# A decoder layer's window projections ahead of its prefix, the convolution's taps inside it, and two running sums on VectorE

## The edit

The order of everything ahead of the output projection is new. Eight of the window's input slabs (the low-rank decay input and seven of the eight convolution slabs) are multiplied unsplit, block by block, as the conditioning weights arrive; the first shift vector is computed by VectorE as the scale is, and no longer by TensorE. One convolution slab and the queries, keys and gates follow, split by ScalarE and VectorE, with the scores. Only then comes the prefix. VectorE does the convolution's taps beside it, nine to a tile, all 31 of each channel group there and in order; the group norm's matmuls run between the tiles, and the values are projected after it. The two running sums of the prefix are added on VectorE, right behind the key product of the tile, and not on GpSimd. The tiles of the prefix have memory of their own, and PSUM banks are given by a fixed table. The channel mixer's work is the same.

```diff
...
+WHOLE = [("a", 0), ("ug", 0), ("uv", 0), ("ug", 1), ("uv", 1), ("ug", 2), ("uv", 2), ("ug", 3)]
+NW = len(WHOLE)
...
-STREAM = [("ada", KD), SLABS[0]] + [("ada", m) for k in range(1, KD) for m in (KD + k, k - 1)] + [SLABS[1], ("ada", KD - 1)]
...
+STREAM = []
+for _k in range(KD):
+    STREAM += [("ada", KD + _k), ("ada", _k)] + ([("whole", 2 * _k), ("whole", 2 * _k + 1)] if 2 * _k < NW else [])
+STREAM += SLABS[:2] + [("wk", 0)] + SLABS[2:6] + [("xt", 0), ("x", 0)] + SLABS[6:8] + [("xt", 1), ("x", 1), SLABS[8]]
 _ada = list(range(16, 40))
-for _s in range(2, len(SLABS)):
+for _i in range(2, NPRE):
+    STREAM += [("xt", _i), ("ada", _ada.pop(0)), ("x", _i), ("ada", _ada.pop(0))]
+STREAM += [SLABS[_s] for _s in range(SLAB["v", 0], SLAB["gate", 0])]
+for _s in range(SLAB["gate", 0], len(SLABS)):
     STREAM.append(SLABS[_s])
-    if _s % 2 and 5 <= _s < NPS:
-        STREAM += [("ada", m) for m in _ada[:2]]
-        _ada = _ada[2:]
     if SLABS[_s][0] == "down" and 1 <= SLABS[_s][1] <= 8:
...
+TAP_ORDER = [(_g, _k) for _g in range(4) for _k in range(TAPS)]
...
 
             nc.gpsimd.memset(la_sum[:, :], 0.0).then_inc(sem["la_sum"], 1)
             nc.gpsimd.memset(acck[:, :], 0.0).then_inc(sem["acck"], 1)
-            for n in range(NPRE):
-                if n < NPRE - 1:
-
-                    pool.wait_ge(sem["l_done"], n + 1)
-                    pool.wait_ge(sem["la_sum"], n + 1)
-                    nc.gpsimd.tensor_tensor(la_sum[:, :], la_sum[:, :], la[n % 2][:, :], ALU.add).then_inc(sem["la_sum"], 1)
-                else:
-                    round_hi(NPS)
-                    take_lo(NPS + 1)
-                    round_hi(NPS + 2)
-                pool.wait_ge(sem["kn_done"], n + 1)
-                pool.wait_ge(sem["acck"], n + 1)
-                nc.gpsimd.tensor_tensor(acck[:, :], acck[:, :], kn[n % 2][:, :], ALU.add).then_inc(sem["acck"], 1)
-                if 1 <= n < 3:
...
-            def shift1(m):
-
-                pe.wait_ge(*arrived(("ada", m)))
-                if m >= 4:
-                    pe.wait_ge(sem["shb_ready"], m - 3)
-                w = raw_of(("ada", m))[:, :].rearrange("p (k n) -> p k n", n=P)
-                for k in range(KD):
-                    last = mm(ps[m % 4][:, 0:P], w[:, k, :], c_b[:, k, :], start=(k == 0), stop=(k == KD - 1))
-                last.then_inc(sem["shift_done"], 1)
...
+            for k in range(KD):
+                pe.wait_ge(sem["sqw_done"], k + 1)
+                last = mm(ps[6][:, 0:W], ones[:, :], hx[:, k, :], start=(k == 0), stop=(k == KD - 1))
+            last.then_inc(sem["msw_done"], 1)
+
+
+            def block_of(j, k):
+                cols = mixed if WHOLE[j][0] == "a" else whole
+                w = plain[j][:, k * P:(k + 1) * P]
+                return mm(ps[j][:, 0:cols.stop - cols.start], w, hx[:, k, cols], start=(k == 0), stop=(k == KD - 1))
+
+            for k in range(KD):
+                pe.wait_ge(sem["h_masked"], k + 1)
+                for j in range(min(2 * k, NW)):
+                    ins = block_of(j, k)
+                    if k == KD - 1:
+                        ins.then_inc(sem["whole_done"], 1)
+                for j in range(2 * k, min(2 * k + 2, NW)):
+                    pe.wait_ge(*arrived(("whole", j)))
+                    for before in range(k + 1):
+                        block_of(j, before)
+
+            pe.wait_ge(sem["h_lo"], KD)
+            project(("uv", 3), whole, range(KD), halves)
...
-            def keys(n):
-
-                b = n % 2
-                dve.wait_ge(sem["e_done"], n + 1)
-                if n >= 2:
-                    dve.wait_ge(sem["acck"], n)
-                V.scalar_tensor_tensor(kn[b][:, :], kk[b][:, 0:256], v("valid", n), dec[b][:, :], ALU.mult, ALU.mult)\
-                    .then_inc(sem["kn_done"], 1)
-
...
+            def keys(n):
+
+                b = n % 2
+                dve.wait_ge(sem["e_done"], n + 1)
+                V.scalar_tensor_tensor(kn[b][:, :], kk[b][:, 0:256], v("valid", n), dec[b][:, :], ALU.mult, ALU.mult)\
+                    .then_inc(sem["kn_done"], 1)
+                if n < NPRE - 1:
+                    dve.wait_ge(sem["la_sum"], n + 1)
+                    V.tensor_tensor(la_sum[:, :], la_sum[:, :], la[b][:, :], ALU.add).then_inc(sem["la_sum"], 1)
+                dve.wait_ge(sem["kn_done"], n + 1)
+                dve.wait_ge(sem["acck"], n + 1)
+                V.tensor_tensor(acck[:, :], acck[:, :], kn[b][:, :], ALU.add).then_inc(sem["acck"], 1)
...
+            rest = len(TAP_ORDER) - tap_at[0]
+            for n in range(NPRE + 1):
+                here = min(9, len(TAP_ORDER) - tap_at[0])
+                if n < NPRE:
+                    b = n % 2
+                    dve.wait_ge(sem["a_done"], n + 1)
+                    dve.wait_ge(sem["rstd_pre"], n + 1)
+                    if n == 0:
+                        dve.wait_ge(sem["bias_ready"], 1)
+                    r = stat[:, NPRE + n:NPRE + n + 1]
+                    V.scalar_tensor_tensor(kk[b][:, 0:NKA], ps[4 + b][:, 0:NKA], r, bias[:, :], ALU.mult, ALU.add)\
+                        .then_inc(sem["kk_done"], 1)
+                    dve.wait_ge(sem["kk_done"], n + 1)
+                taps(min(2, here))
+                if n:
+                    keys(n - 1)
+                for _ in range(2):
+                    if left:
+                        mod_tile(left.pop(0))
+                taps(max(0, min(3, here - 2)))
+                if n in (5, 9, 12):
+                    group_scaled({5: 0, 9: 1, 12: 2}[n])
+                if n < NPRE:
+
+                    dve.wait_ge(sem["z_ln"], n + 1)
+                    V.scalar_tensor_tensor(la[b][:, :], ps[6][:, 0:256], 0.0, zt[:, :], ALU.min, ALU.subtract).then_inc(sem["la_done"], 1)
+                taps(max(0, here - 5))
+                if n >= NPRE - 3:
+                    through_split(("v", n - NPRE + 3))
+            block_sums(16, 24)
+            dve.wait_ge(sem["mod_sum"], KD + 1)
+            scaled(scale2[:, :], 32, 8, v("g2", 0, 8), "scale2_ready")
+            dve.wait_ge(sem["scale2_ready"], 1)
+            V.tensor_scalar(scale2_in[:, :], scale2[:, :], v("inside"), None, ALU.mult)
+            V.tensor_scalar(shift2_in[:, :], mod[:, 24:32], v("inside"), None, ALU.mult).then_inc(sem["scale2_ready"], 1)
+            group_scaled(3)
+            through_split(("v", 3))
+
...
```

More of the change, by code:

```diff
@@ new lines @@
+for _s in range(SLAB["gate", 0], len(SLABS)):
+    SLOT[SLABS[_s]] = (2, 3, 5, 4, 0, 1)[(_s - SLAB["gate", 0]) % 6]
+SLOT_FREE = {("q", 1): ("whole_done", 5), ("k", 0): ("whole_done", 6), ("k", 1): ("whole_done", 7), ("g", 0): ("whole_done", 8),
+             ("pw", 0): ("a_done", 13), ("pw", 1): ("a_done", 14), ("out", 2): ("b_done", 13), ("out", 3): ("b_done", 14)}
+for _s, _n in enumerate(SLABS):
+    _old = [_t for _t in range(_s) if SLOT[SLABS[_t]] == SLOT[_n]]
+    if _n not in SLOT_FREE and _old:
+        SLOT_FREE[_n] = ("slab_done", _old[-1] + 1)
@@ L136 @@
         HI[_s], LO[_s] = ("pool", "dve") if _n[0] == "gate" else ("act", "pool")
-    elif _n[0] == "out" and _n[1] in (3, 5, 7):
-        HI[_s], LO[_s] = "act", "dve"
-    elif _s >= NPS + 6:
+    elif _n[0] == "pw" or _n[0] == "out" and _n[1] not in (3, 5, 7):
         HI[_s], LO[_s] = "act", "pool"
     else:
[L142 to L151, removed]
+        HI[_s], LO[_s] = "act", "dve"
@@ L233, in view @@
             return v.rearrange("p (a t) -> p a t", **dims) if dims else v
[L235 to L250, removed]
+        wk = arena[:, place["v_tok"]:place["v_tok"] + KD * NKA].rearrange("p (k n) -> p k n", k=KD)
+        shb = arena[:, place["sc"]:place["sc"] + KD * P].rearrange("p (k n) -> p k n", k=KD)
+        junk_first = arena[:, place["u"]:place["u"] + D]
+        junk = arena[:, place["state"]:place["state"] + D]
         c_b = arena[:, place["conv"]:place["conv"] + D].rearrange("p (k n) -> p k n", k=KD)
@@ new lines, in _ @@
+            for head in range(HEADS):
+                rest = slice(0, 64) if head % 2 else slice(64, 128)
+                nc.gpsimd.memset(q_st[rest, head, :], 0.0).then_inc(sem["zero_set"], 1)
+                pool.wait_ge(sem["zero_set"], head + 1)
+            pool.wait_ge(sem["vec_in"], 16)
+            for k in range(KD):
+                pool.wait_ge(sem["h_mod"], k + 1)
+                nc.gpsimd.tensor_scalar(hx[:, k, 0:HALO], hx[:, k, 0:HALO], v("inside"), None, ALU.mult).then_inc(sem["h_masked"], 1)
+                pool.wait_ge(sem["h_masked"], k + 1)
+                nc.gpsimd.tensor_scalar(h_hi[:, k, :], hx[:, k, :], 1.0, 0.0, ALU.mult, ALU.add).then_inc(sem["h_hi"], 1)
@@ L531, in shift_bias @@
-            def shift_bias(k):
+                    ins = three(dst, wh[:, k, :], wl[:, k, :], xh[:, k, cols], xl[:, k, cols], first and k == ks[0],
+                                last and k == ks[-1])
+                if last:
+                    ins.then_inc(sem["slab_done"], 1)
```

(215 more changed lines are left out.)

831 lines of the change are left out of this document (291 added, 540 removed).

## The program it belongs to

```python
h = modulate(rms_norm(x, norm1_g), sh1, sc1)          # sh, sc, gt: six blocks of silu(c) @ ada_w + ada_b
q, k, v, g_out, a_lr, u = split(h @ w_in)
log_a = log_sigmoid(a_lr @ w_alpha + b_alpha) / 16
# gated linear attention, 4 heads: S_t = diag(exp(log_a_t)) S_{t-1} + k_t^T v_t ;  o_t = q_t S_t
o = rms_norm(gla_chunked(q, k, v, log_a), gla_norm_g) * silu(g_out)
u = u_val * sigmoid(u_gate)
u = causal_depthwise_conv(u, conf_dw_w, conf_dw_b)    # 31 taps, 512 channels
u = silu(group_norm(u)) @ conf_pw_w + conf_pw_b
x = x + gt1 * (concatenate([o, u]) @ w_out)
h = modulate(rms_norm(x, norm2_g), sh2, sc2)
z_gate, z_val = split(causal_depthwise_conv(h @ w_up, ffn_dw_w, ffn_dw_b))   # 3 taps
x = x + gt2 * ((silu(z_gate) * z_val) @ w_down)
return rms_norm(x, final_g)                            # D = 1024, SEQ = 2048, float32
```

## Baseline

| what | value |
|---|---|
| median of 3 runs | 571.3 us (564.98 to 571.85) |
| profiled execution, its time and the span of the core shown | 563.19 us, 561.4 us |
| spans of the cores | 555.7 to 561.4 us |
| busy: TensorE, VectorE, ScalarE, GpSimd | 497.0, 407.2, 229.4, 229.1 us |
| granted TensorE clock of the core shown, mean | 0.914 |
| convolution taps on VectorE (L1226, in the window of 160 to 325 us) | 116, 82.5 us, 752 ns each |
| output projection's first matmul starts | 311.89 us |
| DMA | 95.23 MB |

### Profiler output for the unedited kernel

How to read it: one execution, slowest core, us unless ns; L and a number is a source line. 1 busy time by engine, 2 the same in 40 slices (tenths; PEclk the granted TensorE clock), 3 DMA queues, 4 the chain that set the end, 5 groups by cost and what they waited for, 6 DMA issues and landing times.

```text
span 561.4 us, 8524 instructions; the slowest of 8 cores (555.7 to 561.4 us)
## 1 busy us (share of the span) xinstructions
PE 497.0 (89%) x3254; PEld 455.8 (81%) x3254; DVE 407.2 (73%) x631; ACT 229.4 (41%) x449; POOL 229.1 (41%) x144
## 2 busy tenths in 40 slices
PE   1898999999969968699969894999999999999993
PEld 1775877778749958599858893989999999999993
DVE  1431445535575999999984757799999998888864
ACT  4236544555422613414528342524242443343434
POOL 0001433132552373727951327154445465646502
PEclk9998999999998986778867787799999999999998
DMA  7999999784325241202470243146666776554202
GB/s 216 331 336 325 320 340 330 229 256 148 115 75 171 91 149 41 75 20 57 131 207 0 93 171 112 39 151 215 236 222 230 218 251 197 197 189 151 76 2 75
DMA packets 27419, 95.23 MB, mean 170 GB/s; under 512 B 3297, under 2 KB 4594, under 8 KB 27122
## 3 DMA queue, kind: packets, MB, share of 16 engines
q1 hardware_dynamic: 27378, 94.68, 51.9%
HBM read 93.62 MB, written 1.05 MB: 169 GB/s over the span
## 4 chain that ended last, share of the span: by engine, by line
DVE 38%; PE 28%; issue 15%; DMA 7%; POOL 7%; ACT 3%; SPq 1%; DVEq 0%; POOLq 0%
DVE arena L1226 14%; DVE w_lo L1110 9%; PE ps L496 8%; PE ps L497 8%; PE ps L498 8%; POOL arena L421 4%; DVE arena L1124 3%; DMA x_tok<-in_xp 3%; DVE arena L1443 2%; DMA xt_ch<-in_xt 2%; DMA raw<-in_ada 2%; POOL arena L414 1%; PE ps L528 1%; DVE arena L1224 1%; POOL hx L428 1%
## 5 line engine op out<-in xcount | busy, mean ns | idle before, releaser
L496 PE MATMUL ps<-h_hi,w_hi 128*128 128x258 f32 (+1 forms) x584 | 179.1, 307 | 30.1 <-DVE h_lo L1416 8.2
L405 POOL TENSOR_TENSOR w_lo<-raw,w_hi 128x1024 fp32r<-128x1024 f32 (+1 forms) x49 | 128.1, 2623 | 173.7 <-ACT w_hi L835 173.6
L497 PE MATMUL ps<-h_lo,w_hi 128*128 128x258 f32 (+1 forms) x584 | 175.4, 300 | 0.0
L498 PE MATMUL ps<-h_hi,w_lo 128*128 128x258 f32 (+1 forms) x584 | 175.1, 300 | 0.0
L496 PEld LDWEIGHTS ps<-h_hi,w_hi 128*128 128x128 f32 x584 | 121.3, 208 | 34.2 <-issue 26.4
L497 PEld LDWEIGHTS ps<-h_lo,w_hi 128*128 128x128 f32 x584 | 121.9, 209 | 0.1
L498 PEld LDWEIGHTS ps<-h_hi,w_lo 128*128 128x128 f32 x584 | 121.8, 208 | 0.0
L1110 DVE TENSOR_TENSOR w_lo<-raw,w_hi 128x1024 fp32r<-128x1024 f32 x50 | 104.0, 2116 | 1.6 <-POOL w_hi L400 1.6
L1226 DVE SCALAR_TENSOR_TENSOR arena<-arena,vec 128x258 f32<-128x258 f32 x116 | 82.5, 752 | 1.7
L835 ACT ACTIVATE w_hi<-raw 128x1024 fp32r<-128x1024 f32 (+1 forms) x74 | 73.0, 1024 | 1.1 <-PE ps L568 1.1
L1124 DVE SCALAR_TENSOR_TENSOR arena<-raw,c_row 128x1024 f32<-128x1024 f32 x40 | 55.9, 1398 | 23.2 <-DMA raw<-in_ada 23.2
(11 more groups left out here) (181 smaller groups left out, 630.0 us busy)
## 6 DMA issues: line engine op xcount, KB each, us to landing
raw<-in_ada SPq DMA_DIRECT2D x48, 512.0 KB, 10.8
raw<-in_wup SPq DMA_DIRECT2D x44, 512.0 KB, 5.4
raw<-in_wdown SPq DMA_DIRECT2D x22, 512.0 KB, 4.8
raw<-in_win SPq DMA_DIRECT2D x20, 512.0 KB, 4.0
xt_ch<-in_xt SPq DMA_DIRECT2D x14, 512.0 KB, 12.5
x_tok<-in_xp SPq DMA_DIRECT2D x14, 512.0 KB, 13.4
raw<-in_wout SPq DMA_DIRECT2D x8, 512.0 KB, 5.0
resid<-in_xw SPq DMA_DIRECT2D x1, 1152.0 KB, 20.0
```

Source lines behind the costliest of these rows:

```text
L405: nc.gpsimd.tensor_tensor(lo, r, hi.bitcast(F32), ALU.subtract).then_inc(sem["lo_pool"], 1)
L496: mm(dst, wh, xh, start=start, stop=False)
L497: mm(dst, wh, xl, start=False, stop=False)
L498: return mm(dst, wl, xh, start=False, stop=stop)
```

## Forecast, written ahead of the run

TensorE's 8.92 us a tile, just above VectorE's 8.5, was to bound the prefix; the stages summed to 282 us at the output projection, before 311.9, so 571 - 30 = 541 us, 8 times in 10 between 526 and 558.

## Timing with the edit

Run time went up by 6.8%.

The changed kernel took 606.06 us (median of 4 runs, 600.02 to 611.61) against 568.14 us before (median of 4, 563.78 to 571.85): slower by nearly 7%. Runs in which the cores of one die were granted a lower clock than the others and took longer, of which the changed kernel's slowest is one, are left out of the ratio, 1.068 with a 95% interval of 1.054 to 1.081, and of the medians from here on.

A forecast was written before the change was run, and what follows sets the result against it.

The forecast's parts named there:

- the prefix would keep its pace: Prefix: about 9.2 us a tile with the group norm's matmuls, absorbing 111 taps; 14 tiles end at 229 us.
- 8.5 us on VectorE: VectorE per prefix tile: taps 3.7, conditioning 2.6, key product, scaling and decay about 1.4, sums about 0.8 us.
- 8.92 on TensorE: Prefix: TensorE never pauses and a tile takes 104.80 - 95.88 = 8.92 us, taken from the kernel before.
- a gain of 30 us: Output projection's first matmul: from 311.9 us to 282, with nothing behind it changed.
- The eight unsplit slabs: Start of the window: 24 slabs at 337 GB/s and 64 unsplit blocks end near 58 us.
- the prefix starts: Ahead of the prefix: nine split slabs, keys, scores and bias bring the time to 100 us.
- nine taps cost: VectorE in each prefix tile: nine convolution taps take 3.7 us.
- The rival named: Prefix: taps at 752 ns make it 12 us a tile, 39 us more, 580 us; no chance of its own given.
- the 0.40 us that the sum used: VectorE's taps in the prefix: short price of a tap alone, 8.45 / 21 us, charged because GpSimd is nearly silent.
- The prediction's 0.8 us: VectorE in each prefix tile: the two running sums take about 0.8 us.
- its 2.6 us: VectorE in each prefix tile: two conditioning tiles take 2.6 us.

## Afterwards

### Why the prediction was wrong

**The cause.** The prefix of the changed kernel runs in a ring through the load queue: the state products of a tile let go a token load, a conditioning load stands behind it in the same in-order queue, VectorE waits for it (71.2 us in all) ahead of the decay, and TensorE waits for the decay (44.1 us) ahead of the next state products. A tile takes 15.9 us instead of 8.92. With nothing changed but that both conditioning loads are issued ahead of their tile's token loads, one turn earlier, the kernel took 538.2 us and a tile 9.2 us; with the load order kept and VectorE's conditioning products moved behind the decay, it took 549.1 us and 9.7 us a tile. As changed it took 606.06 us, and 598.0 us in a later session, on the chip of that second edit. So the ring costs about 61 us, the difference of the spans of 597.9 and 536.5 us. It is more than the whole loss of 38 us.

**The step that failed.** The prediction said that the prefix would keep its pace, about 9.2 us a tile. It compared the engines' work for a tile, 8.5 us on VectorE and 8.92 on TensorE, and took the larger, as if every operand were there. It never asked when the loads are let go. The code had the answer: the buffers of the tokens that the state products read went from 8 to 4, so their load waits for the tile four back instead of eight, and the stream put a conditioning load behind it (giving the buffers back was not tried). DMA was busy for 0.31 to 0.48 of the time in most of the new prefix: the loads were few enough, only late.

**The rest of the sum held nearly.** With the ring broken the kernel took 538.2 us, and the prediction was 541. That they lie so close is partly luck: the 541 was 571 less a gain of 30 us, while this kernel gained 23.5 us on the 561.73 of the kernel before on its chip. The eight unsplit slabs end at 57.9 us (predicted 58), the prefix starts at 99.4 (100), and with the ring broken a tile takes 9.22 us (9.2) with all its taps, with VectorE busy for 36.95 of 40 us, which is the 8.5 us a tile of the prediction (nine taps cost 4.4 us and not 3.7, which the overlap of neighbouring instructions made up). From the prefix's end to the channel mixer some of the gain went: the channel mixer starts at 336.1 us instead of 360.2, 24 us earlier where the output projection ahead of it had been forecast 30 us earlier.

**The rival named was the wrong one.** The way to the other side was to be dear taps, 752 ns each. They cost 486 ns in the prefix, 20% above the 0.40 us that the sum used, and GpSimd was silent beside them. The prediction called its 0.40 us the price of a tap alone, but a split on GpSimd ran beside the later ones of those 21 taps, from 249.10 us on; six taps with GpSimd idle (from 239.57 us, 2.48 us) give 0.41 us, so the price itself was read rightly. When 2 columns stood in place of 258 in the prefix's taps, so that most of the convolution was left out, the tile fell only from about 16 to 14.7 us and the kernel took 584.4 us: VectorE's work did not hold the prefix. That rival's 580 us lies nearer to the measured time than the forecast does, but by a mechanism that was not at work, which is why a time alone shows no cause.

**The sums on VectorE.** They do not carry the loss: with the sums alone back on GpSimd and the load order left, the kernel took 598.1 us, and as changed 598.0 in the later session, though on two chips. In the kernel with its loads mended, moving them back to GpSimd left a tile at 9.22 us. They cost VectorE 0.84 us a tile; on GpSimd they slow VectorE's taps (486 to 527 ns) and conditioning products (1222 to 1388 ns) by 0.7 us a tile. The prediction's 0.8 us for them was right, and so was its 2.6 us for the two conditioning products.

**Where the waiting is done.** The conditioning load was issued at 204.90, right behind the token load of 204.52, and the queue had stood for 142.4 us in all in the token loads' waits. The page "DMA: Bandwidth & Descriptors" of the Trainium skill states, in its section "Anatomy of one DMA — SWDGE (gpsimd) path", that DMA engines do not wait on semaphores: a wait is served by the issuing sequencer, before dispatch. The trace agrees. With the ring broken the queue still stood for 85.2 us in the same waits and the prefix lost nothing by it: what counts is which load stands behind the wait.

**Why the waits cost more than their length.** In a turn of the ring of 16.8 us (one release of a load to the next) the landing takes 6.2 us, the conditioning product, taps and decay 3.0, and TensorE's products the rest. After its wait of about 5 us TensorE is slower: eight state products took 3.38 us instead of the 1.89 that they took right after, and the two decay products 1.22 and 1.06 us instead of the 0.59 each of the kernel with its loads mended. The granted clock of the prefix is 0.83, and 0.96 there. The slower products make 1.5 + 0.6 + 0.5 us in a turn, inside the ring, so a late load costs more than the wait for it.

### What to carry to other kernels

When a change moves work beside loads, write down for each load what lets it go, not only when it is needed: its own buffer's wait, and the waits of every load ahead of it in the queue. If what lets it go depends on work that waits for it, the stage runs at the sum of the ring and not at the pace of its busiest engine. A load that is free to go belongs ahead of one that must wait; and a product whose result nobody needs yet belongs behind the one that the critical engine waits for.

### What was not expected of the hardware

- A step of VectorE's taps in a dependent chain costs 486 ns on average (79 of them, 38.4 us), while two chains interleaved took 8.45 / 21 = 0.40 us a tap in the kernel before. No experiment was made on it, so that the chain is the reason is not shown.
- With the sums back on GpSimd, its add of 128x256 took 1.64 us beside VectorE's conditioning products and 0.75 us where it stood earlier in the tile, and of the two products of a tile the second took 1.55 us instead of 1.23 (1388 ns instead of 1222 as a mean of both). Moved to VectorE the same add takes 0.42 us. The page "SBUF — State Buffer" of the Trainium skill states, in its section "SBUF: two separate sides", that the two engines take turns at a shared port pair, held for a whole instruction, when VectorE has two inputs in SBUF and GpSimd reads there; both slowing at once agrees with it.
- TensorE pays for a wait after it, too. In the 20 us stretches of the changed prefix, with a wait of some 5 us in every tile, the granted clock lay between 0.76 and 0.91, and the products right behind a wait took 1.8 times their time (3.38 against 1.89 us for eight). Behind one such wait the granted clock was 0.50 from 214.20 to 216.30 us, the lower of its two levels, 1.2 against 2.4 GHz, and 1.00 from 219.50 us on. With the loads mended the same stage was granted 1.00 (140 to 180 us, TensorE busy for all of it), and so was the changed kernel's channel mixer (97.71 us busy of 100, from 400 us, and 1.00 on every one of the eight cores).
